# State-space scan: the small products of a chunk in one step of the weight stream

**Trace summary.** The page is one execution under the profiler, slowest core; times in us unless marked ns, Lnnn a source line. Parts: engine busy times, 40 slices in busy tenths (PEclk is TensorE's granted clock), DMA queues, the critical chain, the costliest instruction groups (busy, mean ns, idle before and its releaser), DMA issues.

```text
span 1503.0 us, 25611 instructions
## 1 busy us (share of the span) xinstructions
PE 1456.9 (97%) x10216; PEld 1155.7 (77%) x10216; DVE 879.8 (59%) x1221; ACT 617.9 (41%) x961; POOL 196.0 (13%) x233
## 2 busy tenths in 40 slices
PE   5999999999999999999999999999999999999896
PEld 4777777777788878788887888888887776767675
DVE  3586677777535754964546432344344876666744
ACT  4564444454555423331234331244323545353434
POOL 0000000000027888820005000000000000000000
PEclk8999999999999999999999999999998999999998
DMA  9432222222345565532332333233332212111111
GB/s 312 117 81 74 82 71 71 71 71 71 84 125 151 160 168 169 167 100 89 101 92 84 96 101 98 86 97 99 98 99 59 84 43 57 44 44 40 51 40 56
DMA packets 263404, 142.89 MB, mean 95 GB/s; under 512 B 4805, under 2 KB 261882, under 8 KB 263290
## 3 DMA queue, kind: packets, MB, share of 16 engines
q1 hardware_dynamic: 263290, 141.26, 33.1%
HBM read 139.14 MB, written 2.10 MB: 94 GB/s over the span
## 4 chain that ended last, share of the span: by engine, by line
PE 91%; DVE 5%; ACT 1%; issue 1%; DMA 1%; SPq 0%; DVEq 0%; ACTq 0%
PE PS L589 25%; PE PS L591 23%; PE PS L590 23%; PE PS L801 1%; DVE Hl L1827 1%; PE PS L1071 1%; PE PS L1087 1%; PE PS L765 1%; PE PS L806 1%; PE PS L785 1%; PE PS L1079 1%; PE PS L660 1%; PE PS L1027 1%; PE PS L968 1%; PE PS L1098 1%
## 5 line engine op out<-in xcount | busy, mean ns | idle before, releaser
L589 PE MATMUL PS<-Hh,whi 128*128 128x512 f32 x1234 | 517.8, 420 | 7.8 <-ACT Y L1597 4.1
L591 PE MATMUL PS<-Hh,wlo 128*128 128x512 f32 x1234 | 482.4, 391 | 0.0
L590 PE MATMUL PS<-Hl,whi 128*128 128x512 f32 x1234 | 481.7, 390 | 0.0
L1815 DVE TENSOR_TENSOR wlo<-raw,whi 128x1024 fp32r<-128x1024 f32 (+2 forms) x211 | 281.3, 1333 | 112.8 <-ACT whi L1253 112.3
L589 PEld LDWEIGHTS PS<-Hh,whi 128*128 128x128 f32 x1234 | 232.0, 188 | 72.0 <-issue 18.3
L1253 ACT ACTIVATE whi<-raw 128x1024 fp32r<-128x1024 f32 (+2 forms) x211 | 221.8, 1051 | 149.0 <-PE PS L591 146.2
L591 PEld LDWEIGHTS PS<-Hh,wlo 128*128 128x128 f32 x1234 | 231.7, 188 | 50.3
L590 PEld LDWEIGHTS PS<-Hl,whi 128*128 128x128 f32 x1234 | 232.4, 188 | 45.6 <-issue 6.5
L487 POOL TENSOR_TENSOR mbuf<-mbuf,cact 128x1024 f32<-128x1024 f32 x32 | 62.2, 1945 | 447.1 <-DMA mbuf<-in_w_mod_dram 447.1
L589 PE MATMUL PS<-YBh,whi 128*128 128x512 f32 x256 | 99.6, 389 | 0.0
L590 PE MATMUL PS<-YBl,whi 128*128 128x512 f32 x256 | 99.6, 389 | 0.0
(11 more groups left out here) (418 smaller groups left out, 1812.6 us busy)
## 6 DMA issues: line engine op xcount, KB each, us to landing
raw<-in_w_in_dram SPq DMA_DIRECT2D x106, 512.0 KB, 4.0
raw<-in_w_ff_dram SPq DMA_DIRECT2D x64, 512.0 KB, 4.1
mbuf<-in_w_mod_dram SPq DMA_DIRECT2D x32, 512.0 KB, 3.9
wm<-in_w_mod_dram SPq DMA_DIRECT2D x8, 1024.0 KB, 9.8
raw<-in_w_branch_ssm_dram SPq DMA_DIRECT2D x16, 512.0 KB, 4.0
raw<-in_w_out_dram SPq DMA_DIRECT2D x10, 512.0 KB, 4.1
raw<-in_w_branch_gm_dram SPq DMA_DIRECT2D x8, 512.0 KB, 4.2
raw<-in_w_out_dram SPq DMA_DIRECT2D x6, 448.0 KB, 3.8
```

The lines of the kernel that those rows point to most:

```text
L589: pe.matmul(bank[:, :], whi[s][:, k, :], xh[:, kk, :], start=kk == 0, stop=False)
L590: pe.matmul(bank[:, :], whi[s][:, k, :], xl[:, kk, :], start=False, stop=False)
L591: last = pe.matmul(bank[:, :], wlo[s][:, k, :], xh[:, kk, :], start=False, stop=t == end - 1 and k == (order or range(kt))[-1])
L1815: v.tensor_tensor(wlo[s][:, 0:kt, :], raw[s][:, 0:kt, :], whi[s][:, 0:kt, :].bitcast(F32), ALU.subtract).then_inc(s_wlo, 1)
```

**Timings so far.**

- median of 3 runs: 1501.77 us (1501.4 to 1505.04)
- the profiled execution, its own time / its span: 1504.19 us / 1503.0 us
- TensorE products busy: 1456.9 us (97%)
- TensorE weight loads busy (beside products): 1155.7 us (77%)
- VectorE busy: 879.8 us (59%)
- ScalarE busy: 617.9 us (41%)
- chain that ended last: TensorE 91%, VectorE 5%
- granted TensorE clock, mean: 0.988
- 36 wide products in an undisturbed slice stream, first start to last start: 451.76 to 459.70 us: 0.227 us each

**Reference program.**

```python
def step(state, inp):                       # one chunk of 128 tokens
    x_c, a_c, B_c, C_c = inp
    cum = jnp.cumsum(a_c, axis=1)
    cum_t = jnp.moveaxis(cum, 1, -1)
    seg = cum_t[..., :, None] - cum_t[..., None, :]
    decay = jnp.exp(jnp.where(causal, seg, -jnp.inf))
    cb = jnp.einsum('bign,bjgn->bgij', C_c, B_c)
    y_intra = jnp.einsum('bgij,bghij,bjghp->bighp', cb, decay, x_c)
    y_inter = jnp.einsum('bign,bghpn->bighp', C_c, state) * jnp.exp(cum)[..., None]
    last = cum[:, -1]
    w_end = jnp.exp(last[:, None] - cum)
    new_state = state * jnp.exp(last)[..., None, None] + jnp.einsum(
        'bjgn,bjgh,bjghp->bghpn', B_c, w_end, x_c)
    return new_state, y_intra + y_inter
```

**Modification.** On TensorE, `output` and `state_new` of chunk c and then `decay_sums`, `turned` and `exp_rows` of chunk c+1 stand in one step, 10c+12; the first two products of chunk 0 stand together in step 2. A group has 5 steps with small products in place of 18. ScalarE's exponentials and copy for the chunk, and VectorE's update of the state, move to later steps accordingly. No instruction is added or removed.

```diff
@@ TensorE, ssd(g)
             for s in range(48):
                 for c in range(NC):
-                    if s == 10 * c:
-                        decay_sums(c)
-                    if s == 10 * c + 1:
-                        turned(c)
-                    if s == 10 * c + 2 and c > 0:
-                        exp_rows(c)
-                    if s == 10 * c + 8 and c < NC - 1:
-                        state_new(c)
                     if s == 10 * c + 12:
                         output(c)
+                        if c < NC - 1:
+                            state_new(c)
+                for c in range(NC):
+                    if s == 10 * c + 2:
+                        decay_sums(c)
+                        turned(c)
+                        if c > 0:
+                            exp_rows(c)
                 yield
@@ ScalarE, ssd(g)
-                    if s == 10 * c + 1:
+                    if s == 10 * c + 3:
                         decays(c, 0)
-                    if s == 10 * c + 2:
+                        natural(c)
+                    if s == 10 * c + 4:
                         decays(c, 1)
-                    if s == 10 * c + 3:
-                        natural(c)
@@ VectorE, ssd(g)
-                    if s == 10 * c + 10 and c < NC - 1:
+                    if s == 10 * c + 13 and c < NC - 1:
                         state_next(c)
```

**Forecast.** TensorE, busy 97% of the span, was taken as the bound. About 2 us saved against up to 4.5 us of open load gave +2.5 us; half the difference was taken, +1.2 us: 1503 us, between 1496 and 1508.

**Effect.** New time over old: 0.9983, so close to no change.

The changed kernel takes 1500.89 us (median; 1498.46 to 1503.73) where the kernel before takes 1503.82 us (1501.4 to 1505.8) beside it. The medians differ by 2.9 us; the ratio over these runs is 0.9983, 95% interval 0.9977 to 0.9990, which is 2.6 us less (1.5 to 3.5), under 0.3%.

A forecast was written before the change was run, and what follows sets the result against it.

The forecast's parts named there:

- TensorE alone counts: Whole scan: TensorE, busy 97% of the span, sets the end; ScalarE and VectorE keep about a step or more of slack.
- The saving of 2 us: Leaving and resuming the wide products around the small ones: 0.08 us saved per chunk, 24 joined chunks, about 2 us.
- The state product's open load: State product behind the narrow output products: one load not hidden, up to 0.19 us per joined chunk, 4.5 us added.
- The loads said to stay open: Identity's load behind the state product and row products' load behind the transposes: both still not hidden in the new order.
- The strongest other way: Returns to wide products: 104 fewer at about 0.09 us, about 8 us less, 1494 us; faster by over 0.3% given 0.25.

**Why the prediction missed the direction.**

The prediction was 1503 us, 1.2 us slower than before, within 1496 to 1508 us; most likely less than 0.3% either way. The time was 1500.89 us against 1503.82 us beside it, 0.17% faster (0.10 to 0.23%). The size class and the range held; the direction did not.

**Main cause.** The change makes the small products cheaper by 1.45 us over the whole scan (362.45 to 361.00 us). Of that, 1.41 us lie in the stretch by which each part was measured (331.57 to 330.16 us between the same two products of TensorE, 22 of the 24 joined chunks). It is the sum of junctions that pull in opposite directions. Made one at a time in the kernel before, the transposes directly behind the decay sums took 1.67 us off, the state product directly ahead of the decay sums took 0.93 us off, and the state product directly behind the narrow output products put 0.78 us on. The three add up to -1.82 us; the 0.41 us to -1.41 us would be what is left, the row products behind the transposes and what the junctions do to each other, and was not run alone. A second trace of the kernel before gave 331.57 us again, so these are not noise.

**TensorE alone counts: right.** It was busy through the whole 360 us from 74 to 434 us in both kernels, at a granted clock of 1.00, and the later steps of ScalarE and VectorE made it wait for nothing.

**The saving of 2 us: near in size, in part by luck.** It was put at 0.08 us for each of 24 joined chunks, reasoned from the identity's load of 0.10 us. The two cheaper junctions, each alone, gave 1.67 + 0.93 = 2.60 us. But the larger of them, between decay sums and transposes, has nothing to do with that load; it occurs 32 times in the scan (30 in the stretch), since it also holds for the first chunk of each group. What is saved there is a return to the wide stream: behind the short row products of the decay sums the first wide product takes 0.31 us in place of 0.227. And the identity's load, open behind a wide product in the kernel before, delayed the identity by only 0.01 us.

**The state product's open load, up to 4.5 us: the step that failed.** The mechanism was there. Behind the narrow output products the load of the state product starts with its own product, while behind a wide product it starts 0.23 us ahead. But the whole duration of a load, 0.19 us for each of 24, was taken as its upper price, and half of the sum as the likely one, which with the rest gave a cost above the saving. With this junction alone in the kernel before, the stretch grew by 0.78 us, 0.035 us a time. This is net of a return that the junction takes away. Gross it is 0.09 us: behind the narrow products the state product takes 0.53 us to the next start, the identity's, and behind a wide one 0.44 us. The step out of the narrow products is not new: it takes 0.32 us whether the row products follow (in the kernel before) or the state product (in the changed one). With 0.78 us in place of the 4.5 us, and the saving of 2 us as it was put, the prediction's own sum gives 1.2 us less time, near the measured 1.41 us. A load's length is not its price: the price is how much later the next start comes.

**The loads said to stay open: wrong.** The prediction kept the identity's load and that of the row products open in the new order. Behind the state product the identity's load starts 0.21 us ahead (279.86 against 280.07), and behind the transposes that of the row products starts 0.11 us ahead (280.96 against 281.07). Starting ahead was worth little, though: the state product and the decay sums together gained 0.042 us a time, not the identity's 0.10.

**The strongest other way, 8 us from 104 fewer returns at 0.09 us each: not so.** The count itself was wrong: a group had 15 steps with small products, not 18, and 80 returns go (74 in the stretch, by the traces). Returns do cost about 0.09 us (0.31 in place of 0.227), but a junction between small products costs too, so that the difference of the two is what counts. With the state product back alone in its own step, which brings 22 returns back, the stretch took 328.91 us, 1.25 us less than with the change. With the state product moved ahead of the output in the same step, at an unchanged number of returns, it took 328.45 us, 1.71 us less.

**What stays open.** The times differ by 2.6 us (1.5 to 3.5), the whole scan by 1.45 us. The rest lies in code that the change doesn't touch. The boundary between the two blocks, where the granted clock falls to a mean of 0.61 over ten us before and 0.66 after, took between 10.19 and 12.78 us in the eight traces whatever the change: the kernel before showed 12.78 and 12.25 us, but the kernel with the state product ahead of the output 12.56 us. The stretch from the norm ahead of the feed-forward to the first product of its second half took between 94.19 and 95.13 us, also whatever the change. Whether the change moves these places by arriving at another moment was not tried.

On the loads, the Trainium skill, "TensorE: Matmul & The Clock Gate", in its first table (row on the engine queue depth), says that TensorE's queue is a partial reorder window that pulls weight loads ahead of products in flight. This case agrees for float32 loads of 128 columns behind wide products (0.23 us ahead); behind products of 64 weight columns the next load came 0.00 us ahead. Its section "LDWEIGHTS (loading the stationary operand)" gives the columns divided by 1.2 in ns; by that, an estimate for 128 columns is 107 ns. The bf16 loads of 128 columns here took 96 to 98 ns, the float32 ones 188 ns, so for those the trace decides.

**What to carry to other kernels.**

When small products are to stand between wide ones, don't count the switches; price each junction by the distance of starts, from the end of one kind to the second product of the next. An open load is a price only where the next start comes later for it: directly behind narrow products (64 weight columns) a bf16 product did better here than the float32 one. For a change of a tenth of a per cent, read a stretch between two fixed instructions: here it repeated to 0.01 us, where whole times spread over some 5 us.

**What the runs showed of the hardware that was not expected.**

- A weight load did not start ahead in three places: into the 64-column products from a wide one (L801), out of them into each product that followed (L785, L775, L751), and for the bf16 identity behind a wide float32 product (L751). Behind the float32 state product the same identity load did start ahead, by 0.21 us.
- An open load was not always a delay. The identity's, behind a wide product, moved its start by 0.01 us (0.24 us in place of 0.227). Out of the 64-column products the next start came after 0.32 us, whether the product behind was bf16 (the row products) or float32 (the state product); but the float32 one then took 0.53 us to the start behind it in place of 0.44.
- Small products of 128 columns behind each other, of other types and shapes, cost little to change: L755 to L765 0.23 us for four products, against 0.20 us to a wide product, which then took 0.31 us in place of 0.227.
